# All gate and up products over 512 columns, the convolution's middle tap on ScalarE, and modulation strips loaded and summed as half groups

## The diff under test

- `is_wide` becomes true for gate and up in all three feed-forward blocks.
- The middle tap of the convolution moves to ScalarE (`middle_tap`, two activations with scale and bias a group); VectorE waits for it on `tap_ready` and does the shifted taps.
- The modulation is cut anew: 16 groups of 512 columns as two halves each, and 4 units of 256. FFN1 takes one half a step: groups 0 to 4, and the first half of group 5 in its last step. The second half of group 5 is summed in the PLE gate stage, FFN2 takes groups 6 to 15, FFN3 the 4 units. FFN1's loop on SP and on VectorE becomes four turns of two steps.
- In FFN1's step on VectorE the half stands between the gate's sum and the convolution (`conv_step`), and at the start of FFN1 between the first convolution and `lo(b + 3)`.
- `final_ln` and `final_ready` become one semaphore.

```diff
-ADA_UNITS = FSTEP
-ADA_TAIL = (9 * D - 256 * FSTEP - 512 * FSTEP) // 256
-MOD_AT = [0, 2 * FSTEP, 6 * FSTEP, 9 * KT]
+ADA_GROUPS, ADA_TAIL = 16, 4
+MOD_AT = [0, 20, 64, 9 * KT]
+ADA_FIRST = 6
...
-        is_wide = [(0, 1, 1), (0, 0, 1)]
+        is_wide = [(1, 1, 1), (1, 1, 1)]
...
+            def ada_half(g, r):
+
+                if not (isinstance(g, int) and g == 0):
+                    sp.wait_ge(sem(f"ada{r}_used"), g)
+                c = slice(512 * g, 512 * g + 512) if isinstance(g, int) else bass.ds(512 * g, 512)
+                sp.dma_start(kview(adar[r], 4), adaw[:, 4 * r:4 * r + 4, c]).then_inc(sem(f"ada{r}_loaded"), 16)
...
-                    ada_unit(0)
+                    ada_half(0, 0)
+                    ada_half(0, 1)
...
+                if b == FFN1:
+                    with sp.Fori(0, 4) as m:
+                        for r in range(2):
+                            step(2 * m + (1 + r), False)
+                            ada_half(m + 1, r)
...
-                    ada_unit(FSTEP - 1)
-            ada_group(0, 0)
-            ada_group(0, 1)
+                    ada_half(5, 1)
+            ada_half(ADA_FIRST, 0)
+            ada_half(ADA_FIRST, 1)
             ffn(FFN2, *(A[f"ffn1_{w}_2"][0] for w in ("w1", "w3", "w2")), group, 1)
...
-                if j < 2:
-                    ada_group(FSTEP - 1, j)
...
+                def middle_tap(i, src):
+
+                    for t in range(2):
+                        if isinstance(i, int):
+                            w, c = (colsA[:, 22 * j + 2 * i + t:22 * j + 2 * i + t + 1] for j in (1, 3))
+                        else:
+                            w, c = (colsA[:, bass.ds(2 * i + (22 * j + t), 1)] for j in (1, 3))
+                        ins = a_.activation(f_t[:, t, :], src[:, t, :], ACT.Identity, bias=c, scale=w)
+                    ins.then_inc(sem("tap_ready"), 1)
...
-                    if is_wide[GATE][f]:
-                        low_part(i, GATE, f_low, "gate_low")
+                    low_part(i, GATE, f_low, "gate_low")
+                    if f == 0:
+                        act.wait_ge(sem("gate_sum"), sums(f, GATE) + i + 1)
+                        middle_tap(i + 1, f_sum)
                     hi(b + 5, i)
                     act.wait_ge(sem("actf_ready"), FSTEP * f + i + 1)
...
                     hi(b + 3)
+                    act.wait_ge(sem("wt_used"), b + 1)
+                    middle_tap(0, psX[:, 2, :].rearrange("p (a s) -> p a s", a=2))
                 first_gate()
...
+                dve.wait_ge(sem("tap_ready"), i + first + 1)
...
-                    link(v_.tensor_scalar(ft, gatep[:, t, :], tap(1), tap(3), ALU.mult, ALU.add))
...
+            def ada_piece(g, r):
+
+                dve.wait_ge(sem(f"ada{r}_loaded"), 16 * g + 16)
+                if r:
+                    dve.wait_ge(sem("ada0_used"), g + 1)
+                elif isinstance(g, int) and g == 0:
+                    dve.wait_ge(sem("cond_ready"), 1)
+                acc = adacc[:, 0:512]
+                ada_sums(r, 4, acc, r == 0)
+                if r:
+                    dve.wait_ge(sem("ada1_used"), g + 1)
+                    ada_parted(acc, 512, ada_parts[:, 16 * g:16 * g + 16] if isinstance(g, int) else ada_parts[:, bass.ds(16 * g, 16)])
...
+            def conv_step(b, i, g, r):
+
+                last = isinstance(i, int) and i == FSTEP - 2
+                gate_sum(0, i)
+                ada_piece(g, r)
+                conv(0, b + 2, i, 1)
+                lo(b + 5, i)
+                hidden(0, b + 3, i, 1)
+                if last:
+                    hidden_lo(0, i, 1, 2)
+                    return
+                lo(b + 6, i)
+                lo(b + 7, i)
+                hidden_lo(0, i, 1)
...
                     conv(f, b, 0, 0)
+                    ada_piece(0, 0)
                 piece(f, -1, 0)
...
+                    conv_step(b, 0, 0, 1)
+                    links, turns = 11, 4
+                    start, chain[1] = chain[0], links
+                    with dve.Fori(0, turns) as m:
+                        chain[2] = m
+                        for r in range(2):
+                            conv_step(b, 2 * m + (1 + r), m + 1, r)
...
+                if j == 1:
+                    ada_piece(5, 1)
...
-                pe.wait_ge(sem("ada_part"), (FSTEP, 2 * FSTEP, 2 * FSTEP + ADA_TAIL)[f])
+                pe.wait_ge(sem("ada_part"), (5, ADA_GROUPS, ADA_GROUPS + ADA_TAIL)[f])
```

More of the change, by code:

```diff
@@ L447, in tail @@
                     ada_tail(i)
-            ffn(FFN1, A["w_ffn_gate"][0], A["w_ffn_up"][0], A["w_ffn_down"][0], unit, 1)
+            ffn(FFN1, A["w_ffn_gate"][0], A["w_ffn_up"][0], A["w_ffn_down"][0], last_half, 1)
             load(PLE, [(kview(raw[PLE % 3], 2), A["w_ple"][0].rearrange("(k p) n -> p k n", p=P))])
@@ L1358, in conv, with ada_sums @@
                 ins.then_inc(sem("conv_ready"), 1)
[L1360 to L1367, removed]
+            def ada_sums(r, ks, acc, first):
+                w = kview(adar[r], ks)
                 for k in range(ks):
                     c = condT[:, 4 * r + k:4 * r + k + 1]
-                    if r == 0 and k == 0:
+                    if first and k == 0:
                         ins = v_.tensor_scalar(acc, w[:, k, :], c, None, ALU.mult)
@@ L1403, in piece @@
             def piece(f, i, part):
-                if f == 0 and part:
-                    ada_piece(i + 1)
                 if f == 1:
-                    ada_piece(i + 1 + FSTEP, part, 4, i + 1)
+                    ada_piece(i + 1 + ADA_FIRST, part)
                 if f == 2 and part and isinstance(i, int) and i + 1 < ADA_TAIL:
-                    ada_piece(i + 1 + 2 * FSTEP)
+                    ada_last(i + 1)
+            def conv_step(b, i, g, r):
[11 more added lines that the diff above has]
+                hidden_lo(0, i, 1)
             def step(f, b, i):
                 last = isinstance(i, int) and i == FSTEP - 2
[L1415 to L1418, removed]
+                gate_sum(f, i)
                 lo(b + 5, i)
-                piece(f, i, 0)
+                if f == 2 or not last:
+                    piece(f, i, 0)
                 hidden(f, b + 3, i, 1)
@@ L1460, in ffn @@
                 if f == 0:
[L1461 to L1468, removed]
-                with dve.Fori(peel, FSTEP - 2) as i:
-                    chain[2] = i
-                    step(f, b, i)
-                assert chain[0] - start == links, (chain[0] - start, links)
-                chain[0], chain[1], chain[2] = start + links * (FSTEP - 2), 0, 0
-                step(f, b, FSTEP - 2)
+                    conv_step(b, 0, 0, 1)
[5 more added lines that the diff above has]
+                            conv_step(b, 2 * m + (1 + r), m + 1, r)
+                else:
+                    peel = (0, 0, ADA_TAIL - 1)[f]
+                    for i in range(peel):
+                        step(f, b, i)
+                    links, turns = (0, 7, 0)[f], FSTEP - 2 - peel
+                    start, chain[1] = chain[0], links
+                    with dve.Fori(peel, FSTEP - 2) as i:
+                        chain[2] = i
+                        step(f, b, i)
+                assert chain[0] - start == links, (chain[0] - start, links)
+                chain[0], chain[1], chain[2] = start + links * turns, 0, 0
+                if f == 0:
+                    conv_step(b, FSTEP - 2, 5, 0)
+                else:
+                    step(f, b, FSTEP - 2)
                 if f == 2:
```

51 lines of the change are left out of this document (23 added, 28 removed).

## What the kernel has to compute

```python
# block 1 (after its attention and recurrence):
a = h @ w_gate; u = h @ w_up                      # 1024 -> 2816
c = conv_b + ap[:, 0:S]*conv_w[0] + ap[:, 1:S+1]*conv_w[1] + ap[:, 2:S+2]*conv_w[2]   # ap: a, padded by one token
x = x + (gelu(c) * u) @ w_down
gate = sigmoid(rmsnorm(x) @ w_ple_gate); x = x + (p @ w_ple) * gate
x = rmsnorm(x, final_norm_g)
# block 2:
mod = (silu(c_2) @ ada_w_2 + ada_b_2)             # 1024 -> 9 x 1024: shift, scale and gate of three sublayers
x = x + 0.5 * mod[2] * swiglu(modulate(x), w1, w3, w2)      # FFN2, 2816 wide
x = x + mod[5] * mixer(modulate(x))
x = x + 0.5 * mod[8] * swiglu(modulate(x), v1, v3, v2)      # FFN3, 2816 wide
```

## Baseline

| | |
|---|---|
| time, median of 3 runs | 1007.86 us (1007.78 to 1008.65) |
| the profiled execution, from its first to its last instruction | 1008.1 us |
| mean granted TensorE clock | 0.995 |
| TensorE busy | 970.1 us, 96% |
| VectorE busy | 818.2 us, 81% |
| ScalarE busy | 513.6 us, 51% |
| transfers | 199.86 MB, 198 GB/s over the span |
| FFN1's ten steps, about | 202 to 375 us |
| FFN2's ten steps, about | 434 to 605 us |

### Profiler output for the unedited kernel

How to read it: one execution, slowest core, us unless ns; L and a number is a source line. 1 busy time by engine, 2 the same in 40 slices (tenths; PEclk the granted TensorE clock), 3 DMA queues, 4 the chain that set the end, 5 groups by cost and what they waited for, 6 DMA issues and landing times.

```text
span 1008.1 us, 17772 instructions
## 1 busy us (share of the span) xinstructions
PE 970.1 (96%) x6971; PEld 900.9 (89%) x6975; DVE 818.2 (81%) x1224; ACT 513.6 (51%) x625; POOL 23.2 (2%) x19
## 2 busy tenths in 40 slices
PE   6989979999999999999999998999999999999998
PEld 6989847899999999999999998988889998888886
DVE  6797984799989889799989898888984859765655
ACT  4788255543343445644443436646556464444442
POOL 1000000200000001000000000000000010000000
PEclk9999999999999999999999999999999999999999
DMA  7763321577877766469988884553332456755541
GB/s 240 226 188 126 126 84 49 173 238 238 262 253 246 242 217 219 158 238 319 333 311 302 311 281 113 180 167 126 126 125 98 166 184 223 258 199 186 189 167 42
DMA packets 163162, 199.86 MB, mean 198 GB/s; under 512 B 13232, under 2 KB 138154, under 8 KB 163114
## 3 DMA queue, kind: packets, MB, share of 16 engines
q1 hardware_dynamic: 163114, 199.20, 59.6%
HBM read 198.13 MB, written 1.05 MB: 198 GB/s over the span
## 4 chain that ended last, share of the span: by engine, by line
PE 67%; DVE 18%; ACT 5%; issue 5%; SPq 2%; DMA 2%; POOL 0%; DVEq 0%; ACTq 0%
PE psX L1815 11%; PE psX L1850 11%; PE psX L1810 6%; PE psX L1811 6%; DVE wlo L993 4%; PE psA L1810 3%; PE psA L1815 3%; PE psA L1811 3%; ACT whi L510 2%; PE psX L1820 2%; PE psX L1878 2%; PE psX L1888 2%; PE psA L1827 2%; PE psA L1828 2%; PE psX L1822 2%
## 5 line engine op out<-in xcount | busy, mean ns | idle before, releaser
L993 DVE TENSOR_TENSOR wlo<-raw,whi 128x2048 fp32r<-128x2048 f32 x151 | 346.1, 2293 | 76.3 <-ACT whi L510 75.9
L510 ACT CAST whi<-raw 128x2048 fp32r<-128x2048 f32 x150 | 285.8, 1908 | 173.0 <-PE psA L1815 67.0
L1810 PE MATMUL psX<-hboth,whi 128*128 128x256 f32 x720 | 176.3, 285 | 0.6 <-ACT scr L611 0.6
L1811 PE MATMUL psX<-hboth,whi 128*128 128x256 f32 x720 | 174.8, 283 | 0.0
L1815 PE MATMUL psX<-hboth,wlo 128*128 128x256 f32 x1200 | 156.0, 283 | 0.0
L1815 PEld LDWEIGHTS psX<-hboth,wlo 128*128 128x128 f32 x1200 | 151.2, 192 | 2.3
L1810 PEld LDWEIGHTS psX<-hboth,whi 128*128 128x128 f32 x720 | 138.4, 192 | 1.7 <-ACT scr L611 0.8
L1811 PEld LDWEIGHTS psX<-hboth,whi 128*128 128x128 f32 x720 | 138.4, 192 | 0.3 <-issue 0.2
L1850 PE MATMUL psX<-hboth,whi 128*128 128x512 f32 x480 | 114.4, 391 | 0.0
L1373 DVE SCALAR_TENSOR_TENSOR adacc<-scr,small,adacc 128x256 f32<-128x256 f32 (+1 forms) x175 | 105.4, 602 | 5.8
L1850 PEld LDWEIGHTS psX<-hboth,whi 128*128 128x128 f32 x480 | 88.8, 188 | 17.7
(11 more groups left out here) (374 smaller groups left out, 1705.9 us busy)
## 6 DMA issues: line engine op xcount, KB each, us to landing
raw<-in_ffn_w SPq DMA_DIRECT2D x66, 1024.0 KB, 5.1
scr<-in_ada_w SPq DMA_DIRECT2D x36, 1024.0 KB, 7.2
raw<-in_w_in SPq DMA_DIRECT2D x33, 1024.0 KB, 5.7
raw<-in_w_ffn_gate SPq DMA_DIRECT2D x11, 1024.0 KB, 5.1
raw<-in_w_ffn_up SPq DMA_DIRECT2D x11, 1024.0 KB, 5.3
raw<-in_w_ffn_down SPq DMA_DIRECT2D x11, 1024.0 KB, 4.9
raw<-in_w_out SPq DMA_DIRECT2D x8, 1024.0 KB, 5.1
raw<-in_w_ple_gate SPq DMA_DIRECT2D x4, 1024.0 KB, 5.6
```

Source lines behind the costliest of these rows:

```text
L510: a_.copy(whi[b % 3][:, :], raw[b % 3][:, :]).then_inc(sem("hi_ready"), 1)
L993: v_.tensor_tensor(wlo[b % 3][:, :], raw[b % 3][:, :], whi[b % 3][:, :].bitcast(F32), ALU.subtract).then_inc(sem("lo_ready"), 1)
L1810: pe.matmul(dst, wh, xh, start=start, stop=False, skip_group_check=True)
L1811: pe.matmul(dst, wh, xl, start=False, stop=False, skip_group_check=True)
```

## Timing with the edit

The edit cost 0.93% of the run time.

The changed kernel takes 1017.32 us (median of 4 runs, 1017.12 to 1019.2) beside 1008.08 for the kernel before (4 runs, 1007.78 to 1008.65): ratio 1.0093, 95% interval 1.0081 to 1.0105. It is 0.9% slower. Forecast were 1016.1 us, range 1010.5 to 1019.5.

The account below looks back on a forecast made before the run. TensorE was taken to bound the feed-forward loops, the order of other engines' queues the stretch between. Terms -4.0 -1.8 +2.9 -1.4 -1.1 +10.9 +2.0 +0.7 sum to +8.2: 1016.1 us as a median, range 1010.5 to 1019.5.

Parts of the forecast that it names:

- PLE gate, +10.9: PLE gate: a waiting modulation load holds up chunk 58, its ScalarE cast and TensorE's last half product; +10.9 us.
- The clock, +2.0 and +0.7: TensorE's clock halves after idling: +2.0 us behind the PLE gate's gap, +0.7 behind the stall at FFN1's start.
- Start of FFN1, +2.9: Start of FFN1: later convolution and a modulation half delay the hidden product that TensorE needs; +2.9 us.
- Wide FFN1, -4.0: FFN1 loop: twenty gate and up products become wide, saving 0.20 us each; -4.0 us.
- Ends of FFN1, -1.4: End of FFN1: fold no longer waits, x 7 bound by TensorE's last output; -1.4 us.
- FFN2, -1.8, and its end, -1.1: FFN2: ten up products become wide, the first saving swallowed, -1.8 us; at its end the fold's wait goes, -1.1 us.
- rival 2: FFN2 loop: VectorE becomes the bound; 1018.1 us at 17.1 a step, 1020 at 17.3; chance 0.12.
- Rival 1: PLE gate: the late loads are hidden and the change pays; 1003.4 us, chance 0.08.
- Rival 3: PLE gate: short stall, chunk 58 lands after the bare bytes and the clock is kept; 1011.0 us, chance 0.08.

Follow-up runs that it names:

- e1: Changed kernel with the waiting modulation load moved behind the loads of chunks 58 and 59 in SP's queue; ratio 0.9973 to the kernel before.
- after: The changed kernel itself, against the kernel before; 1017.32 us, ratio 1.0093.
- e9: Changed kernel with 42 matmuls of zeros filling TensorE's gap in the PLE gate only; ratio 1.0084 to the kernel before.
- e11: Changed kernel unaltered, timed again on another chip; ratio 1.0097 to the kernel before.
- e2: Changed kernel with ScalarE's two middle taps of group 0 ahead of the cast of chunk 23; ratio 1.0060 to the kernel before.
- e3: Changed kernel with VectorE's first modulation halves moved later at the start of FFN1; ratio 1.0051 to the kernel before.
- e4: Changed kernel with the edits of e1, e2 and e3 together; ratio 0.9934 to the kernel before.
- e8: e4 with VectorE's low part of chunk 53 behind the update of x 5 instead of x 3; ratio 0.9938 to the kernel before.
- e6: Kernel before with only the up products of FFN2 made wide; ratio 0.9999 to the kernel before.
- e5: Changed kernel with matmuls of zeros in both gaps, 12 at FFN1's start and 34 in the PLE gate; ratio 1.0090 to the kernel before.
- e7: Changed kernel with the up products of FFN1 and FFN2 narrow again, gates wide; ratio 1.0111 to the kernel before.

## Looking back

### Why the prediction was right, step by step

The sum was +8.2; the marks say +8.8, the medians +9.2. The way was right, and so was the place of the loss. That the number came so near is partly luck: by the stages FFN1 and its end came out 1.9 us worse than summed, and the PLE gate with its clock 1.3 us better.

- **PLE gate, +10.9: right.** From ScalarE's first sigmoid of the stage to the half product it takes 22.80 us instead of 11.90. The mechanism is shown by e1, which moves one load and gets 11.89. Two errors in it cancel: by the prediction's own steps the half product starts at 423.2 + 1.2 = 424.4, not at the 424 that it writes, and the delay would be 11.5 less 0.1; but chunk 58 landed after 7.8 us, not 8.3. The 1.2 us between the squares and the half product held by luck (420.21 to 421.47). It was read where TensorE runs eight gain sums there at full clock; after has four left, and they take as long because the clock is at 0.50 (2.08 us by the row at 419.96, 1.13 in e9, where the distance is 0.52).
- **The clock, +2.0 and +0.7.** The mechanism was right, the sizes were not. Of the 2.0 behind the long gap, 0.8 show after the half product's start and 0.7 are inside the 10.9 (1.5 in all, by e9), so 2.0 and 10.9 count part of it twice. At the start of FFN1 it cost 1.4 in the profiled execution, nothing in e11, and 2.9 in e1 (177.39 to e11's 174.50), which lies outside the stated bounds of 0 and 1.5; the recorded 0.7 is none of them.
- **Start of FFN1, +2.9: right**, 3.05 by the row; e2 and e3 show both of its parts.
- **Wide FFN1, -4.0: right.** In e4, where nothing stalls, FFN1 is 4.64 shorter: 0.70 are the fold's wait, 3.9 the products.
- **Ends of FFN1, -1.4: the size that was off.** Between fold and first sigmoid nothing was gained (23.01 after 23.06), so only the fold's wait of 0.70 was. The prediction had x 7 bound by TensorE's last output; that output itself was late, since TensorE's sum of the first pair of squares waited for GpSimd. Its first addition took 2.00 us where it took 0.74 before (rows in the last section), because VectorE's low part of chunk 53 had moved ahead of it. e8 shows it: with that low part later, the wait passes to the next pair.
- **FFN2, -1.8, and its end, -1.1: right** (172.33 to 170.60 us from the first wide to the last down product, and 10.83 to 9.69 from there to the mixer). VectorE's load, put at 16.5 to 16.8, is 16.50: rival 2 was refuted, in e6 as well.
- **Rival 1** (loads hidden, 1003.4) fell for this kernel; with one line elsewhere e1 is its case. It came to 1005.4. The rival's sum has the stall of 2.9 at FFN1's start, but not the clock behind it (0 to 2.9) nor the 0.7 that the end of FFN1 didn't give. **Rival 3** fell: landings of chunk 58 took 7.5 to 10.4 us in the seven executions that have the waiting load ahead of it (after, e2, e3, e5, e7, e9, e11), none the bare 6.0.

The Trainium skill (DMA: Bandwidth & Descriptors, "Anatomy of one DMA — SWDGE (gpsimd) path") would have 58 land after some 6.8 us, an estimate; the seven landings are longer, and the measurement decides.

What stays open: why chunk 58 landed latest (10.38 and 9.02 us) in the two kernels that filled the gap with matmuls. In e5 the transfer ahead of it was late already (7.81 us, and 4.90 to 5.44 in the other six), in e9 it wasn't (5.17). That may be chance; no run separates it. Open as well is what decides whether a short gap lowers the clock.

### What to carry to other kernels

When a load that waits for a buffer is put ahead of others in one in-order queue, it holds up whatever stands behind it. Here the price was paid on TensorE, which needed the held-up chunks only some 20 us later: follow SP's queue down to the first instruction on ScalarE that orders something urgent behind its data. When filler work (here the modulation) is cut anew, read its effect at the first and last step of a loop too, where there may be no slack, and not only inside it. And before a better-shaped product is called worthless, its stalls are to be removed one by one: here the same matmuls read +0.9% with two stalls and -0.7% without them. And a sum that comes out near the measured time doesn't vouch for its terms: compare stage by stage.

### What the runs showed of the hardware

- **The clock after the same gap was not always the same.** TensorE's idle time of 3.05 us at the start of FFN1, behind the same work, was followed by a granted clock of 0.5 in four executions (after, e1, e7, e9; sixteen wide matmuls took 5.31 us in after and 6.81 in e1) and of 1.0 in one (e11: 3.92). Idle times of 0.3 to 1.2 us never lowered it there. The Trainium skill (TensorE: Matmul & The Clock Gate, "What's actually happening") has an idle TensorE gated to 1.2 GHz and says that the point at which the clock changes differs from run to run; the trace agrees, with four stalls followed by the lower level and one not.
- **GpSimd's addition waited for VectorE's low part.** In the kernel before, the first and second addition of that stage took 0.74 and 2.56 us:

```profile
379.24 0.74 POOL L496 TENSOR_TENSOR nb<-nb 128x256 f32<-128x256 f32 x1 [194.71 <-ACT nb L516]
380.15 2.56 POOL L496 TENSOR_TENSOR nb<-nb 128x256 f32<-128x256 f32 x1 [0.17 <-ACT nb L516]
...
379.54 2.58 DVE L993 TENSOR_TENSOR wlo<-raw,whi 128x2048 fp32r<-128x2048 f32 x1
```

The second ran beside the low part and ended 0.6 us after it (382.71 and 382.12). In after the first did: 378.10 + 2.00 = 380.10, and 379.51. The Trainium skill (SBUF — State Buffer, "Who interferes with whom") says that a VectorE instruction with two inputs in SBUF contends with a GpSimd instruction that reads it, by a shared port pair that is an exclusive lock; the trace agrees: each of the two additions ended only 0.59 us behind the low part, and so did the second one of e8 (381.37, and 380.78).
- **One transfer's landing varied**: the same 1 MB, second of four issued one after another behind an empty queue, took 7.5 to 10.4 us (e3 and e5).
